# Own-chunk decay arguments moved from GpSimd to VectorE and ScalarE, and attention units spaced five tile blocks apart

### What is the reference?

```python
proj = rmsnorm(x) @ w_in            # z, xBC, dt_f, dt_b, q, k, v, gate_a, gate_b
xBC = silu(depthwise_conv(xBC))     # xs (32 heads of 64), Bm, Cm (4 groups of 128)
# scan, inside a chunk of 128 tokens (forward; backward is the same on the flipped sequence)
a_cum = cumsum(dt * A)
seg = a_cum[l] - a_cum[s]
decay_in = exp(where(l >= s, seg, -inf))
y_diag = (C @ B.T * decay_in) @ (xs * dt)
# attention: 16 heads, window 128, keys of three blocks, ALiBi, one sink logit per head
scores = where(valid, q @ k.T * 64 ** -0.5 - slope * dist, -inf)
m = max(scores, sink); p = exp(scores - m)
out = (p @ v) / (sum(p) + exp(sink - m))
...
mix = (sigmoid(gate_a) * (norm(y * silu(z)) @ w_ssd) + sigmoid(gate_b) * (out @ w_attn)) @ w_out
x = x + rmsnorm(mix); x = x + rmsnorm((silu(g) * u) @ w_ffn_out)
```

### What does the change do?

Two things are changed. First, the subtraction of the own token's cumulated sum from `seg` (GpSimd, both directions, 128x1024) is gone. The minimum of the two directions on VectorE becomes four instructions of 128x128, each of which subtracts the difference of the two sums of one head (`da_own`) before it takes the minimum, and the exp on ScalarE becomes four instructions of 128x128 with the forward sum of the head as bias (`na_own`). GpSimd makes `da_own` and `na_own` once. Its list has no longer two decay subtractions ahead of the last masks; it goes pair by pair. Second, the placement: a slot is half a step. Before, the scores of unit u took slots 8+4u and 9+4u, its turned probabilities 10+4u and 11+4u, and its product with v 12+4u (13+4u for the last). Now these are 8+5u and 9+5u, 11+5u and 12+5u, and 13+5u. The turn of the attention output goes from step 13 to step 15, ahead of the second block.

```diff
--- before.py
+++ after.py
@@ -94,13 +94,19 @@
 END[2] += [("q", 1)]
 SUM_DT, TURN_Q = 2, 3
 UNITS = 4
-for _u in range(UNITS):
-    (MID if _u < UNITS - 1 else END)[6 + 2 * _u] += [("pv", _u)]
+
+
+def place(slot, tag):
+
+    (MID, END)[slot % 2][slot // 2] += [tag]
+
+
 for _u in range(UNITS):
     for _j in range(2):
-        (MID, END)[_j][4 + 2 * _u] += [("score", _u, _j)]
-        (MID, END)[_j][5 + 2 * _u] += [("turn_p", _u, _j)]
-MID[13] += [("turn_o",)]
+        place(8 + 5 * _u + _j, ("score", _u, _j))
+        place(11 + 5 * _u + _j, ("turn_p", _u, _j))
+    place(13 + 5 * _u, ("pv", _u))
+MID[15] += [("turn_o",)]
 POST = [[] for _ in range(STEPS)]
 _own = [("zg", _j, _k) for _j in range(4) for _k in range(KT)] + [("attn", _k) for _k in range(KT)]
 for _i, _n in ((13, 4), (14, 4), (15, 8), (16, 4), (17, 4), (18, 8), (19, 8)):
@@ -208,6 +214,8 @@
     rtok = const("rtok", [P, NT])
     soft = const("soft", [P, 2, 6, QR])
     dist = const("dist", [P, 3 * CHUNK])
+    da_own = const("da_own", [P, H])
+    na_own = const("na_own", [P, H])
     side = at("side_sb", [1, len(MAYBE)], room(4 * len(MAYBE)), I32)
 
     r1 = room(38 * K)
@@ -438,13 +446,6 @@
                 gp.tensor_tensor(dist[:, c:c + CHUNK], dist[:, c:c + CHUNK], edge, ALU.add).then_inc(S("dist_done"), 1)
 
 
-            def decay_args(q):
-
-                dt_before(q)
-                pool.wait_ge(S("seg_landed"), 32 * (q + 1))
-                gp.tensor_tensor(seg[:], seg[:], acum_own[:, :, 4 * q:4 * q + 4].unsqueeze(3).to_broadcast((P, 2, 4, CHUNK)),
-                                 ALU.subtract).then_inc(S("seg_done"), 1)
-
             def dt_before(q):
 
                 if q == 0:
@@ -459,7 +460,7 @@
 
             def decay_masks(q):
 
-                pool.wait_ge(S("arg_done"), q + 1)
+                pool.wait_ge(S("arg_done"), 4 * (q + 1))
                 gp.tensor_tensor(seg[:, 1], tri[:, 1, :].unsqueeze(1).to_broadcast((P, 4, CHUNK)), dt_row(1, q), ALU.mult
                                  ).then_inc(S("mask_step"), 1)
                 pool.wait_ge(S("mask_step"), 4 * q + 2)
@@ -469,7 +470,7 @@
                 gp.tensor_tensor(seg[:, 1], seg[:, 1], cb[:].unsqueeze(1).to_broadcast((P, 4, CHUNK)), ALU.mult
                                  ).then_inc(S("mask_step"), 1)
                 pool.wait_ge(S("mask_step"), 4 * q + 4)
-                pool.wait_ge(S("decay_done"), q + 1)
+                pool.wait_ge(S("decay_done"), 4 * (q + 1))
                 gp.tensor_tensor(seg[:, 0], seg[:, 0], seg[:, 1], ALU.mult).then_inc(S("w_done"), 1)
                 pool.wait_ge(S("x_own_done"), 2 * q + 2)
                 if q >= 1:
@@ -524,16 +525,13 @@
 
             dt_between()
             dt_weights()
-
-            for i in range(STEPS):
-                q = pair_prep(i)
-                if q is not None:
-                    decay_args(q)
-                if i == STEPS - 1:
-                    decay_args(PAIRS - 1)
-                if q is not None:
-                    decay_masks(q)
-            decay_masks(PAIRS - 1)
+            pool.wait_ge(S("sums_moved"), 3)
+            gp.tensor_tensor(da_own[:], acum_own[:, 1, :], acum_own[:, 0, :], ALU.subtract).then_inc(S("own_args"), 1)
+            gp.tensor_scalar(na_own[:], acum_own[:, 0, :], -1.0, None, ALU.mult).then_inc(S("own_args"), 1)
+
+            for q in range(PAIRS):
+                dt_before(q)
+                decay_masks(q)
 
 
         @block.scalar
@@ -609,8 +607,11 @@
                 sc.copy(h_sb[:].rearrange("p d e -> p (d e)"), ps[:, 5, :]).then_inc(S("h_moved"), 1)
 
             def decay_exp(q):
-                act.wait_ge(S("arg_done"), q + 1)
-                sc.activation(seg[:, 0], seg[:, 0], ACT.Exp).then_inc(S("decay_done"), 1)
+                act.wait_ge(S("own_args"), 2)
+                for r in range(4):
+                    act.wait_ge(S("arg_done"), 4 * q + r + 1)
+                    sc.activation(seg[:, 0, r, :], seg[:, 0, r, :], ACT.Exp, bias=na_own[:, 4 * q + r:4 * q + r + 1]
+                                  ).then_inc(S("decay_done"), 1)
 
             def c_silu():
                 act.wait_ge(S("c_conv"), G * TAPS)
@@ -1054,8 +1055,11 @@
 
             def decay_min(q):
 
-                dve.wait_ge(S("seg_done"), q + 1)
-                ve.tensor_tensor(seg[:, 0], seg[:, 0], seg[:, 1], ALU.min).then_inc(S("arg_done"), 1)
+                dve.wait_ge(S("own_args"), 2)
+                dve.wait_ge(S("seg_landed"), 32 * (q + 1))
+                for r in range(4):
+                    ve.scalar_tensor_tensor(seg[:, 0, r, :], seg[:, 1, r, :], da_own[:, 4 * q + r:4 * q + r + 1], seg[:, 0, r, :],
+                                            ALU.subtract, ALU.min).then_inc(S("arg_done"), 1)
 
             def y_pair(q):
```

### What does the profiler show before the change?

One profiled execution on the slowest core, in us unless ns is written; L12 is line 12 of the kernel. 1 busy time (PEld: TensorE's weight loads), 2 busy tenths in 40 slices (PEclk: granted clock), 3 DMA queues, 4 the chain that ended last, 5 costly groups with the idle time before them and its releaser, 6 DMA issues.

```text
span 598.5 us, 8620 instructions; the slowest of 8 cores (589.8 to 598.5 us)
## 1 busy us (share of the span) xinstructions
PE 568.1 (95%) x2776; PEld 465.1 (78%) x2776; DVE 467.0 (78%) x601; ACT 342.6 (57%) x408; POOL 100.4 (17%) x105
## 2 busy tenths in 40 slices
PE   5989999999999999999999999999879999999995
PEld 2588887888787888888888788887767676888884
DVE  2989999779857676657678777778788997899883
ACT  3656264664736463542735654677569557787771
POOL 2000001762611121410501501050140000000000
PEclk9799999999999999999999999999979999999999
DMA  8963024734122012140336648545699999999960
GB/s 220 315 199 106 2 69 145 112 135 57 50 29 51 28 38 69 36 71 36 102 104 182 201 130 197 173 124 196 192 309 315 339 329 302 316 341 344 343 243 35
DMA packets 22157, 98.56 MB, mean 165 GB/s; under 512 B 2466, under 2 KB 2786, under 8 KB 16354
## 3 DMA queue, kind: packets, MB, share of 16 engines
q1 hardware_dynamic: 19730, 93.79, 49.2%
q10 hardware_dynamic: 2384, 4.23, 6.1%
HBM read 97.45 MB, written 0.56 MB: 164 GB/s over the span
## 4 chain that ended last, share of the span: by engine, by line
PE 71%; DVE 15%; issue 6%; DMA 3%; ACT 3%; DVEq 0%; SPq 0%; ACTq 0%
PE ps L1319 10%; PE ps L1321 10%; PE ps L1320 10%; PE ps L1327 9%; PE ps L1328 9%; PE ps L1330 9%; DVE cacc L958 4%; PE ps L1429 3%; DMA wraw<-wp 2%; DVE llo L1191 2%; PE ps L1576 2%; PE ps L1443 2%; DVE xr L917 1%; DVE wlo L939 1%; PE ps L1445 1%
## 5 line engine op out<-in xcount | busy, mean ns | idle before, releaser
L1319 PE MATMUL ps<-h_all,whi 128*128 128x512 f32 (+1 forms) x336 | 133.4, 397 | 0.9 <-DVE craw L968 0.7
L1321 PE MATMUL ps<-h_all,wlo 128*128 128x512 f32 (+1 forms) x336 | 130.2, 388 | 0.0
L1320 PE MATMUL ps<-h_all,whi 128*128 128x512 f32 (+1 forms) x336 | 129.9, 387 | 0.0
L958 DVE SCALAR_TENSOR_TENSOR cacc<-praw,cols_sb,cacc 128x1024 f32<-128x1024 f32 x80 | 110.5, 1381 | 9.7 <-ACT cacc L590 1.5
L1191 DVE TENSOR_TENSOR llo<-lraw,lhi 128x2048 fp32r<-128x2048 f32 x45 | 100.9, 2287 | 9.1 <-ACT lhi L788 8.9
L939 DVE TENSOR_TENSOR wlo<-wraw,whi 128x1024 fp32r<-128x1024 f32 x76 | 98.0, 1328 | 12.4 <-ACT whi L548 12.2
L548 ACT CAST whi<-wraw 128x1024 fp32r<-128x1024 f32 x76 | 77.8, 1048 | 25.9 <-DMA wraw<-wp 25.9
L788 ACT CAST lhi<-lraw 128x2048 fp32r<-128x2048 f32 x45 | 84.0, 1908 | 6.1 <-PE ps L1330 3.4
L1319 PEld LDWEIGHTS ps<-h_all,whi 128*128 128x128 f32 x336 | 63.1, 188 | 15.1 <-issue 3.3
L1321 PEld LDWEIGHTS ps<-h_all,wlo 128*128 128x128 f32 x336 | 63.1, 188 | 12.9
L1320 PEld LDWEIGHTS ps<-h_all,whi 128*128 128x128 f32 x336 | 63.2, 188 | 11.9
(11 more groups left out here) (234 smaller groups left out, 961.4 us busy)
## 6 DMA issues: line engine op xcount, KB each, us to landing
lraw<-wp SPq DMA_DIRECT2D x45, 1024.0 KB, 12.1
wraw<-wp SPq DMA_DIRECT2D x76, 512.0 KB, 5.8
seg<-cum_d ACTq DMA_DIRECT2D x16, 256.0 KB, 7.8
xr<-xt SPq DMA_DIRECT2D x4, 640.0 KB, 15.0
xr<-xt SPq DMA_DIRECT2D x4, 384.0 KB, 6.6
post<-post SPq DMA_DIRECT2D x2, 512.0 KB, 8.8
x_res<-x_own SPq DMA_DIRECT2D x1, 512.0 KB, 12.2
out<-result SPq DMA_DIRECT2D x2, 256.0 KB, 2.4
```

Of the source, the lines that this page charges most:

```text
L958: ins = ve.scalar_tensor_tensor(dst[:], src[:, :, j:j + CHUNK], w(j), dst[:], ALU.mult, ALU.add)
L1319: te.matmul(dst, wh[:, w], cols_(h_hi, k), start=k == 0, stop=False, skip_group_check=True)
L1320: te.matmul(dst, wh[:, w], cols_(h_lo, k), start=False, stop=False, skip_group_check=True)
L1321: ins = te.matmul(dst, wl[:, w], cols_(h_hi, k), start=False, stop=k == KT - 1, skip_group_check=True)
```

### How fast was the old version?

| | |
|---|---|
| time, median of 3 runs | 600.38 us (599.03 to 600.7) |
| profiled execution | 600.04 us |
| span of the slowest core in it | 598.5 us (cores: 589.8 to 598.5 us) |
| PE busy | 568.1 us, 95% |
| DVE busy | 467.0 us, 78% |
| ACT busy | 342.6 us, 57% |
| POOL busy | 100.4 us, 17% |
| share of the chain of waits: PE, DVE, issue, DMA, ACT | 71%, 15%, 6%, 3%, 3% |

### Faster or slower?

Change in run time: +2.3%.

The changed kernel takes 614.15 us (median of 4 runs, 613.15 to 615.58). Beside it on the same chip the kernel before takes 599.03 to 600.7 us. The ratio is 1.0231, with a 95% interval from 1.0202 to 1.026: the change makes the kernel 2.3% slower, some 14 us.

The account below looks back on a forecast made before the run. The prediction took TensorE to bound the tile stage, with each silu waiting for VectorE's convolution. Its terms, -1.0 - 0.7 - 1.6 - 0.3 - 0.4 + 0.4 + 0.8 = -2.8 us, gave 597.6 us, between 593.5 and 601.5 us.

Parts of the forecast that it names:

- faster as the likeliest case: Whole kernel: faster than the kernel before by over 0.3%, chance 0.62; within 0.3% had 0.25, slower 0.13.
- the new placement thins VectorE's work: Around the silu waits at 157 and 193 us: spreading attention units takes the rest of these waits, 0.3 us gained.
- the attention output turned in a step with much other work: Step 15, with eight own pieces and TensorE already waiting 1.0 us for low parts: about 0.8 us more.
- 0.4 us for the clock: Near 436 us: a shorter silu wait may give back about 0.4 us of reduced clock.
- The strongest way to slower: Step 15 and tail: weight casts 2 us later each, late weights swallow 1.6 us; 602.5 us; slower by over 0.3%: 0.13.
- the lost gain of 1.6 us: Silu wait at 436 us: 1.6 us taken off, swallowed if late weights set the tail.
- GpSimd's subtraction slows VectorE where the two meet: Tile stage: each meeting costs VectorE 1.5 to 1.7 us, mostly hidden, but three lie ahead of silu waits.
- the first two silu waits: At 157 and 193 us: without GpSimd's subtraction, about 1.0 us and 0.7 us taken off.
- the estimates of 1.1 and 1.2 us: Four minima and four exps, replacing 0.69 and 0.63 us: about 1 us a pair, 0.4 us showing at the last.
- the terms of this half: Decay change: gains of 1.0, 0.7 and 1.6 us at silu waits, 0.4 us of clock, against 0.4 us for longer instructions.

### Why was the prediction wrong?

The prediction was 597.6 us, between 593.5 and 601.5 us, with faster as the likeliest case. Measured were 614.15 us, 2.3% slower than the kernel before. The prediction weighed how much work each engine has in a step. It did not ask who holds a PSUM bank at the new places of the attention work.

**The main cause.** Moving the attention units from four to five tile blocks apart makes TensorE meet a PSUM bank that is still held at three spots (the collisions), and wait there 1.8, 1.8 and 4.3 us, 7.9 us in all. On the slowest core the granted clock fell to half (1.2 in place of 2.4 GHz) for 6.8, 10.2 and 6.8 us with them, of which about 1.1 us lie inside the third wait. Half of the rest, 11.3 us, is lost, so that together it is some 19 us. It is shown by taking the collisions out and keeping the five-block spacing: the product with v of two units half a step later, and the probabilities of the last unit half a step earlier. That kernel takes 597.5 us at best and has a ratio to the kernel before of 0.9993 (0.9969 to 1.0017). The sum can also be read on the clock of the trace. These are the turn (transposition) of a B tile ahead of the first collision, a product of the scan (L1447) behind it, the last product with v (L1580) and the last turn of core 1, from the chains of waits of the changed kernel and of the one without collisions:

```profile
176.00 0.89 PE ps L1433 x8
...
220.94 1.73 PE ps L1447 x8
...
318.27 2.62 PE ps L1580 x24
...
453.89 1.94 PE ps L1433 x8
```

```profile
175.10 0.87 PE ps L1433 x8
...
214.84 1.73 PE ps L1447 x8
...
298.61 2.62 PE ps L1580 x24
...
434.20 1.94 PE ps L1433 x8
```

The changed kernel is late by 0.9 us ahead of the first collision and by 6.1 us behind it (1.8 + 3.4 = 5.2 us more). It is late by 19.7 us behind the third, and still by 19.7 us at the end of the tile stage. So the three collisions cost 18.8 us, of which 7.9 us are waits and 10.9 us the clock. Nothing behind the third gives that back; TensorE (PE) was busy for 94% of the span. Against the kernel before the loss is smaller, 15.5 us by the spans of the two profiled executions, because the change also wins. Its waits for the silu (the ScalarE step that ends a tile's convolution) fell from 6.6 to 3.4 us, those for the low parts of weights by 0.8 us, and around the last silu wait the granted clock over 30 us was 0.94 where it was 0.89, some 3 us less at half clock. Together that is some 5.5 us, where 18.8 less 15.5 us leaves 3.3 us; the 2 us between them are not accounted for.

**The step that failed: placement counted as load.** The prediction said that the new placement thins VectorE's work and wins 0.3 us, and that the attention output turned in a step with much other work costs 0.8 us. The placement alone, with GpSimd's subtraction kept, took 619.84 us in its fastest execution; on core 1 its waits for a silu were 8.0 us, not less than the 6.6 us before. What decided was one PSUM bank. The product with v shares bank 2 with C times B. B tiles come every five steps, and units five blocks (two and a half steps) apart meet them with every second product. Twice it falls right behind the turn of a B tile, where VectorE's copy of C times B (cb) out of the bank still waits behind two other copies. With that copy made first and the placement kept, both waits were gone, and from the turn ahead of the first wait to the own-row products of step 13 (those of z and the gates) TensorE took 116.6 us in place of 128.6 us, 12.0 us less. The last half of the turned probabilities came right ahead of these own-row products, which need the same two banks (6 and 7) and waited 4.3 us for two ScalarE copies. These stood behind a table load of 1.28 us, four exps of 1.28 us, a copy of 0.56 us and a middle tap of 1.25 us.

**The step that was missing: what a wait costs beyond itself.** The prediction allowed 0.4 us for the clock, as a gain. It was a loss of some 11 us on the slowest core, more than the waits. With two filler matmuls (1.88 us together) in each of the two waits on cb, the first product started as long behind the turn as before (2.84 us from its start, 2.85 us without the filler). But the clock stayed at 1.00, and TensorE reached the own-row products of step 13 8.0 us (core 1) and 7.9 us (core 0) sooner behind that turn. The Trainium skill's page "TensorE: Matmul & The Clock Gate", section Terms, gives the penalty of a throttled stretch as its length times one less the granted share; 5.2 us of delay for 1.8 us of wait and 6.8 us at half clock agrees with it.

**The strongest way to slower** named in the prediction was late casts of weights in step 15 and at the tail, with 602.5 us. Its terms do not give that figure: two delays of 2 us and the lost gain of 1.6 us, on top of 597.6 us, make 603.2 us. It was not this way. The added 0.8 us in step 15 did not show either: the waits for low parts on core 1 are 0.4 us in the changed kernel, where they were 1.2 us, and 0.9 us in the kernel with no collision.

**What held.** The prediction said that GpSimd's subtraction slows VectorE where the two meet. Without the subtraction and with the old placement the first two silu waits, of 1.1 and 0.9 us, were gone, and the low part ahead of the last convolution took 1.22 us, where it took 2.81 us. The page "GPSIMD Engine Reference" of the Trainium skill, section Specifications, says that GpSimd shares its SBUF interfaces with VectorE, with contention for VectorE instructions that have two SBUF inputs, among others. That low part has two, and the trace agrees. The four minima take 1.14 us and the four exps 1.28 us, near the estimates of 1.1 and 1.2 us. The size of the gain was too large: the terms of this half sum to 3.3 us. The decays alone, with the old placement, took 596.52 us in the one execution in which no core was granted 0.81 of the clock, beside 598.4 to 599.17 us, some 1.9 to 2.7 us less. The last silu wait shrank by 0.5 us and not by 1.6 us: the convolution ended 1.3 us sooner behind the turn ahead of it, but the silu then started 0.8 us behind its end, since ScalarE was busy with eight other activations (2.17 us). The prediction followed VectorE there and not ScalarE's list. With the five-block placement and no collision the gain could not be told from zero.

### What carries over to other kernels?

Before a piece of work moves to another place in TensorE's list, write down for each PSUM bank that it takes who held it last, and how deep the copy that frees it lies in the other engine's list. A distance of which a multiple equals another period of the loop makes such a meeting recur. Price a new wait of TensorE at its length plus half of the stretch at half clock that follows it in comparable rows, and if it can't be avoided, try filler matmuls in it. Compare positions in a trace from a common point just ahead of the change, for here the same core was up to 2.3 us earlier in another run before it came to the change. If a copy frees a shared bank, make it first.

### What was not expected of the hardware?

A wait of 1.8 us followed by 24 small products (128x64) was enough to halve the clock of some cores for 6.8 or 10.2 us, while waits of 1.1 and 0.9 us in the kernel before left it at 1.00. With the placement alone, a wait of 2.17 us for a silu was also followed by a fall, to a mean of 0.91 over 20 us. The same wait did not cost the same on every core: behind the first wait of the changed kernel cores 0, 1 and 7 show a clock of 0.83 over 20 us, cores 2 and 6 show 0.91, and cores 3, 4 and 5 show 1.00. Their spans are 604.9 to 614.0 us; how much of that difference is the clock was not worked out.

There was also a third level of the clock. With the copy of cb made first, cores 1 and 2 of the same die ran the same program between 310 and 400 us like this (us, busy of PE, PEld, DVE, ACT, POOL, then the granted clock):

```profile
310.00:400.00 90.00, 90.00 (x373) 75.76 (x372) 57.33 (x78) 45.57 (x51) 8.42 (x6) 0.81 0.52 140
```

```profile
310.00:400.00 90.00, 89.54 (x424) 74.00 (x424) 65.17 (x88) 53.25 (x62) 10.73 (x8) 1.00 0.48 153
```

Core 1 was granted 0.81 and got 373 matmuls done where core 2 did 424. The stretch began at about 300.5 us, some 6 us behind the end of the half clock of the third wait, and lasted 158 us. In the profiled executions most such stretches began 3 to 9 us behind the end of a half-clock stretch. What sets them off on one core and not on its neighbour was not tried and stays open.
